# Neighbourhood-mixer scores as two fp32r passes over stacked high and low parts

## The diff under test

For the scores, the queries and keys are no longer kept as f32. From each projection block ACT makes the high parts and DVE the low parts:

- `c_q_hi[:, h]` holds the high part of head h's scaled query in both halves of the partitions; `c_q_lo[:, h]` has its low part in the head's own half and zeros in the other; `c_k[:, h]` has the key's high part in the head's own half and its low part in the other.
- The scores are two fp32r matmuls over 128 rows, `c_q_hi` with `c_k` and `c_q_lo` with `c_k`, accumulated in PSUM. The product of low with low is left out, as in the other split products.
- Every query block is now evicted by four ACT copies and then two DVE operations of 64 x 384, every key block by two ACT copies and then two DVE operations. DVE waits for ACT (`halved`), and the block's bank is free when DVE is done.
- The memset of `q` in the last part of "moe0" is gone. Two memsets of 64 x 768 on DVE stand at the start of phase "c"; TensorE waits for them before the first scores.
- The new arrays lie where the output weights were loaded. These now go to the place of `wo_lo`, over the split parts of the projection weights, and are split in place. So SP loads them only when the last projection block is done (`sp_projected`), during the attention of the last pair.
- Some small buffers move within the arena.

```diff
         with ExitStack() as shared:
+            shared.enter_context(nc.sbuf_tensor("below_c_q", [P, NT * D + 2 * DC * TOK + ARENA - DC * D], F32))
+            c_q_hi, c_q_lo, c_k = part("c_q_hi", 2, TOK), part("c_q_lo", 2, TOK), part("c_k", 2, TOK)
...
-                            last = pe.matmul(score_ps[:u.nq, j % 2, u.cols(i)], q(u, h), k(u, h), start=True, stop=True)
+                            passes = q(u, h) if k is None else [(q(u, h), k(u, h))]
+                            for m, (queries, keys) in enumerate(passes):
+                                last = pe.matmul(score_ps[:u.nq, j % 2, u.cols(i)], queries, keys, start=(m == 0), stop=(m == len(passes) - 1))
...
-            def copies(self):
-                out = [split_heads(lambda h, s=s: self.q[:, h, s:s + HALF], self.scale) for s in (0, HALF)]
-                out += [copy_to(self.k[:, s:s + HALF], cols(0, HALF)) for s in (0, HALF)]
-                return out
+            def hi_copies(self, act, n):
+                bank, s = proj_ps[:, n % 2], HALF * (n % 2)
+                own = [slice(h * HD, (h + 1) * HD) for h in range(2)]
+                for h in range(2):
+                    if n < 2:
+                        act.activation(c_q_hi[own[1 - h], h, s:s + HALF], bank[own[h], 0:HALF], ACT.Copy, scale=self.scale)
+                        last = act.activation(c_q_hi[own[h], h, s:s + HALF], bank[own[h], 0:HALF], ACT.Copy, scale=self.scale)
+                    else:
+                        last = act.activation(c_k[own[h], h, s:s + HALF], bank[own[h], 0:HALF], ACT.Copy)
+                last.then_inc(self.halved, 1)
+            def lo_copies(self, dve, n):
...
+                    if n < 2:
+                        last = dve.scalar_tensor_tensor(c_q_lo[own[h], h, s:s + HALF], bank[own[h], 0:HALF], self.scale,
+                                                        c_q_hi[own[h], h, s:s + HALF].bitcast(F32), ALU.mult, ALU.subtract)
+                    else:
+                        last = dve.tensor_tensor(c_k[own[1 - h], h, s:s + HALF], bank[own[h], 0:HALF],
+                                                 c_k[own[h], h, s:s + HALF].bitcast(F32), ALU.subtract)
+                last.then_inc(self.proj.dve_out if n % 2 else self.proj.act_out, 1)
...
+            def sp_projected(self, sp):
+                sp.wait_ge(self.proj.ready, after(6 * C_PAIRS - 1))
...
+            def scores(self, u, h):
+                keys = run_c(c_k[:, h], u.tiles[0], len(u.tiles))
+                return [(run_c(a[:, h], u.tile), keys) for a in (c_q_hi, c_q_lo)]
...
-            def dve_early(self, dve):
-                dve.memset(self.q, 0.0).then_inc(self.zeroed, 1)
...
+                dve.memset(c_q_lo[HD:P, 0].bitcast(F32), 0.0)
+                dve.memset(c_q_lo[0:HD, 1].bitcast(F32), 0.0).then_inc(self.zeroed, 1)
...
-                self.w = Carve(ARENA - DC * D)(DC, D)
+                self.w = Carve(C_PARTS_AT + DC * TOK if l else ARENA - DC * D)(DC, D)
...
-                    if t == NT - 1:
-                        dve.wait_ge(tail_added, after(2 * NT - 1))
-                        mix_c.dve_early(dve)
...
-                     "c": [mids[1].sp_weights, mix_c.sp], "mid1": [mids[1].sp],
+                     "c": [mix_c.sp, mix_c.sp_projected, mids[1].sp_weights], "mid1": [mids[1].sp],
```

More of the change, by code:

```diff
@@ L207, in program @@
             assert C_PARTS_AT + DC * TOK + DC * D <= ARENA - DC * D
+        with ExitStack() as shared:
+            shared.enter_context(nc.sbuf_tensor("below_c_q", [P, NT * D + 2 * DC * TOK + ARENA - DC * D], F32))
+            c_q_hi, c_q_lo, c_k = part("c_q_hi", 2, TOK), part("c_q_lo", 2, TOK), part("c_k", 2, TOK)
         with ExitStack() as shared:
@@ L1396, in pe_pair @@
                 v = lambda u, h, t: self.v[:u.kt, t, (2 * par + h) * HD:(2 * par + h + 1) * HD]
-                self.att.pe(pe, self.units, len(self.units) * pair, self.tiles * pair,
-                            lambda u, h: run_c(self.q[:, h], u.tile),
-                            lambda u, h: run_c(self.k, u.tiles[0], len(u.tiles)), v, self.o_sb, None if last else beside)
-                if v_next and not last:
+                self.att.pe(pe, self.units, len(self.units) * pair, self.tiles * pair, self.scores, None, v, self.o_sb, None if last else beside)
+                if not last:
                     self.proj.pe(pe, blocks, h0, first=4)
@@ L1411, in pe, with act_attend @@
                 self.pe_pair(pe, C_PAIRS // 2 - 1, 1, last=True)
+            def act_attend(self, act, c, par, middle=None, last=False):
+                pair, h0, n = 2 * c + par, 6 * c + (4 if par == 0 else 6), len(self.units)
+                beside = None if last else lambda d: self.act_one(act, pair + 1, h0, d)
+                self.att.act(act, self.units, n * pair, beside, middle)
+                if not last:
+                    self.act_one(act, pair + 1, h0, 2)
+                    self.act_one(act, pair + 1, h0, 3)
             def act_couple(self, act, c, last=False):
-                n = len(self.units)
                 act.wait_ge(self.proj.ready, after(12 * c + 7))
                 self.split_hi(act, 3 * c + 2, qk_hi)
-                self.att.act(act, self.units, n * 2 * c, self.proj.act_beside(act, self.copies(), 6 * c + 4),
-                             None if last else lambda: self.split_hi(act, 3 * c + 3, v_hi))
+                self.act_attend(act, c, 0, None if last else lambda: self.split_hi(act, 3 * c + 3, v_hi))
                 if last:
-                    self.att.act(act, self.units, n * (2 * c + 1))
+                    self.act_attend(act, c, 1, last=True)
                     return
@@ L1423, in act_couple @@
                 self.split_hi(act, 3 * c + 4, qk_hi)
-                copies = self.copies() + self.v_copies()
-                self.att.act(act, self.units, n * (2 * c + 1), self.proj.act_beside(act, copies, 6 * c + 6))
-                self.proj.out(act, 0, copies, 6 * c + 6, first=4)
+                self.act_attend(act, c, 1)
+                self.proj.out(act, 0, [None] * 4 + self.v_copies(), 6 * c + 6, first=4)
             def act(self, act):
-                act.wait_ge(self.zeroed, 1)
-                self.proj.out(act, 0, self.copies() + self.v_copies(), 0)
+                for n in range(4):
+                    self.act_one(act, 0, 0, n)
+                self.proj.out(act, 0, [None] * 4 + self.v_copies(), 0, first=4)
                 with act.Fori(0, C_PAIRS // 2 - 1) as c:
@@ L1433, in act, with dve_attend @@
                 self.act_couple(act, C_PAIRS // 2 - 1, last=True)
-            def dve_early(self, dve):
-                dve.memset(self.q, 0.0).then_inc(self.zeroed, 1)
-            def dve(self, dve):
-                dve.wait_ge(self.zeroed, 1)
-                n, copies = len(self.units), self.copies() + self.v_copies()
-                self.proj.out(dve, 1, copies, 0)
-                def attend(c, par, beside=None):
-                    pair = 2 * c + par
-                    dve.wait_ge(self.biased, after(pair))
-                    self.att.dve(dve, self.units, n * pair, self.tiles * pair, self.bias_of, self.att.normalised(self.o_sb),
-                                 lambda u: tokens_c(aT[:, pair], u.tile), beside)
-                with dve.Fori(0, C_PAIRS // 2 - 1) as c:
-                    attend(c, 0, self.proj.dve_beside(dve, copies, 6 * c + 4))
-                    attend(c, 1, self.proj.dve_beside(dve, copies, 6 * c + 6))
-                    self.proj.out(dve, 1, copies, 6 * c + 6, first=4)
-                c = C_PAIRS // 2 - 1
-                attend(c, 0, self.proj.dve_beside(dve, copies, 6 * c + 4))
-                attend(c, 1)
+            def dve_attend(self, dve, c, par, last=False):
+                pair, h0 = 2 * c + par, 6 * c + (4 if par == 0 else 6)
+                dve.wait_ge(self.biased, after(pair))
+                beside = None if last else lambda d: self.dve_one(dve, pair + 1, h0, d)
+                self.att.dve(dve, self.units, len(self.units) * pair, self.tiles * pair, self.bias_of, self.att.normalised(self.o_sb),
+                             lambda u: tokens_c(aT[:, pair], u.tile), beside)
@@ new lines, in dve @@
+            def dve(self, dve):
+                dve.memset(c_q_lo[HD:P, 0].bitcast(F32), 0.0)
+                dve.memset(c_q_lo[0:HD, 1].bitcast(F32), 0.0).then_inc(self.zeroed, 1)
+                for n in range(4):
+                    self.dve_one(dve, 0, 0, n)
+                self.proj.out(dve, 1, [None] * 4 + self.v_copies(), 0, first=4)
+                with dve.Fori(0, C_PAIRS // 2 - 1) as c:
+                    self.dve_attend(dve, c, 0)
+                    self.dve_attend(dve, c, 1)
+                    self.proj.out(dve, 1, [None] * 4 + self.v_copies(), 6 * c + 6, first=4)
+                self.dve_attend(dve, C_PAIRS // 2 - 1, 0)
+                self.dve_attend(dve, C_PAIRS // 2 - 1, 1, last=True)
```

19 lines of the change are left out of this document (15 added, 4 removed).

## The computation

```python
s = jnp.einsum('bjqhd,bwjchd->bhjqwc', qr, kr).astype(jnp.float32) * scale
s = jnp.where(mask, s + bias[None], NEG_INF)
p = jax.nn.softmax(...)          # over the window of keys
o = jnp.einsum('bhjqwc,bwjchd->bjqhd', p, vr)
```

## Where the time went without the edit

| | us |
|---|---|
| median of 3 runs | 2464.64 (2460.82 to 2466.93) |
| the profiled execution | 2460.91 |
| its span, first to last instruction | 2457.9 |
| PE busy in the span | 2240.3 (91%) |
| DVE, ACT, POOL busy | 1455.8, 1289.2, 345.7 |
| mean granted TensorE clock | 0.952 |

### Its profile

One profiled execution on the slowest core, in us unless ns is written; L12 is line 12 of the kernel. 1 busy time (PEld: TensorE's weight loads), 2 busy tenths in 40 slices (PEclk: granted clock), 3 DMA queues, 4 the chain that ended last, 5 costly groups with the idle time before them and its releaser, 6 DMA issues.

```text
span 2457.9 us, 33778 instructions
## 1 busy us (share of the span) xinstructions
PE 2240.3 (91%) x11932; PEld 1728.0 (70%) x11932; DVE 1455.8 (59%) x2051; ACT 1289.2 (52%) x1621; POOL 345.7 (14%) x254
## 2 busy tenths in 40 slices
PE   4998989998949999999997999999885999999997
PEld 3787876766836777777765887888773777777774
DVE  3223123444367888988884223222455988898886
ACT  4323143444235777677674325333424777767764
POOL 1000023000000222122203212221001122212210
PEclk9998989998969999999996999999987999999998
DMA  3311112000178999999982201010038999999994
GB/s 128 86 44 34 50 57 104 11 21 0 61 267 306 374 385 388 392 384 384 388 307 103 74 24 58 26 45 1 26 130 317 370 381 386 389 392 383 383 392 150
DMA packets 139596, 503.78 MB, mean 205 GB/s; under 512 B 14935, under 2 KB 23511, under 8 KB 136196
## 3 DMA queue, kind: packets, MB, share of 16 engines
q1 hardware_dynamic: 132580, 478.44, 50.8%
q0 software_dynamic: 6944, 24.38, 4.4%
HBM read 472.77 MB, written 31.52 MB: 205 GB/s over the span
## 4 chain that ended last, share of the span: by engine, by line
PE 74%; issue 10%; DVE 4%; ACT 3%; POOL 2%; SPq 1%; DMA 1%; POOLq 0%; DVEq 0%; ACTq 0%
PE proj_ps L1828 15%; PE pT_ps L1828 15%; PE score_ps L1828 14%; PE proj_ps L589 9%; PE proj_ps L1520 5%; PE o_ps L448 4%; PE score_ps L425 4%; PE proj_ps L579 3%; PE pT_ps L436 2%; SPq L1765 1%; POOL arena L1345 1%; PE o_ps L1837 1%; PE o_ps L1864 1%; DMA arena<-normed_rows,moe_gather_idx 1%; ACT arena L530 1%
## 5 line engine op out<-in xcount | busy, mean ns | idle before, releaser
L1814 DVE TENSOR_TENSOR w_lo<-arena,w_hi_more 128x2048 fp32r<-128x2048 f32 x192 | 430.9, 2286 | 118.6 <-ACT w_hi_more L1810 118.6
L1814 DVE TENSOR_TENSOR w_lo<-arena,w_hi 128x2048 fp32r<-128x2048 f32 x192 | 433.0, 2283 | 25.6 <-ACT w_hi L1810 19.7
L1810 ACT ACTIVATE w_hi<-arena 128x2048 fp32r<-128x2048 f32 x192 | 356.6, 1906 | 12.8 <-PE proj_ps L1828 11.3
L1810 ACT ACTIVATE w_hi_more<-arena 128x2048 fp32r<-128x2048 f32 x192 | 355.8, 1903 | 10.6 <-SPq L271 10.6
L603 ACT ACTIVATE arena<-proj_ps 128x512 f32<-128x512 f32 (+5 forms) x84 | 43.2, 514 | 324.3 <-PE proj_ps L589 280.2
L425 PE MATMUL score_ps<-arena 128*128 128x256 f32 (+6 forms) x576 | 164.5, 409 | 30.1 <-DVE arena L605 10.2
L448 PE MATMUL o_ps<-arena 128*128 128x64 f32 (+1 forms) x1360 | 160.5, 261 | 16.0 <-DVE arena L837 7.5
L522 ACT ACTIVATE arena<-pT_ps 128x512 f32<-128x512 f32 (+3 forms) x172 | 90.7, 527 | 152.8 <-PE pT_ps L436 152.2
L448 PEld LDWEIGHTS o_ps<-arena 128*128 128x128 f32 (+1 forms) x1360 | 147.7, 178 | 27.3 <-issue 15.8
L1828 PE MATMUL proj_ps<-w_lo,x_hi 128*96 128x512 f32 x512 | 161.5, 396 | 0.0
L1828 PE MATMUL pT_ps<-w_lo,h_hi 128*96 128x512 f32 x512 | 161.3, 396 | 0.0
(11 more groups left out here) (216 smaller groups left out, 4923.3 us busy)
## 6 DMA issues: line engine op xcount, KB each, us to landing
arena<-w_gate SPq DMA_DIRECT2D x128, 1024.0 KB, 8.2
arena<-w_up SPq DMA_DIRECT2D x128, 1024.0 KB, 8.1
arena<-w_down SPq DMA_DIRECT2D x128, 1024.0 KB, 6.6
aT<-w_a SPq DMA_DIRECT2D x12, 1024.0 KB, 4.9
arena<-w_c SPq DMA_DIRECT2D x12, 1024.0 KB, 5.0
arena<-w_out SPq DMA_DIRECT2D x2, 4096.0 KB, 16.5
residual_rows<-x SPq DMA_DIRECT2D x12, 512.0 KB, 2.7
normed_rows<-arena SPq DMA_DIRECT2D x12, 512.0 KB, 3.6
```

What stands on the lines that cost most here:

```text
L1810: act.activation(self.hi(run, i), self.raw[:, slot], ACT.Copy).then_inc(self.w_hi, 1)
L1814: dve.tensor_tensor(self.lo(run, i), self.raw[:, self.raw_slot(run, i)], self.hi(run, i).bitcast(F32), ALU.subtract).then_inc(self.w_lo, 1)
```

## Timing with the edit

Change in run time: +0.39%.

| | before | after |
|---|---|---|
| median of 10 runs each, us | 2462.33 (2458.54 to 2467.81) | 2472.72 (2468.70 to 2475.53) |
| ratio after to before | | 1.0039, 95% interval 1.0029 to 1.0050 |
| profiled execution; its span | 2460.91; 2457.9 | 2470.94; 2469.0 |
| mean granted clock | 0.952 | 0.944 |
| phase "c": first projection matmul to first output-projection matmul | 402.9 | 414.3 |

The change costs some 10 us, 0.39% (9.6 us by the ratio), where I had forecast -0.7. All of it lies in phase "c", which is 11.4 us longer. Outside it, the phase starts 1.3 us earlier, and what follows it took 713.6 us instead of 712.7; in all the traces of this document that stretch is between 712.7 and 715.9, so the 0.9 says nothing.

The account below looks back on a forecast made before the run. TensorE was taken to bound the attentions, except waits for the value weights' split in pairs 0, 2, 4. Attentions -10.5, evictions +4.8, memset -1.5 and clock +6.5 gave -0.7 us: 2463.9 us, range 2453 to 2473.

Parts of the forecast that it names:

- +6.5 us: TensorE's clock falling to 1.2 GHz after 7 places in the attentions: 6.5 us added, bounds 0 and 17.
- about 1.05 us: Price of a clock fall at the start of each of 4 odd pairs, together 4.2 us.
- 0.6 after each middle: Price of a clock fall in the middle of pairs 0, 2 and 4: 0.6 us each, together 1.8.
- upper bound of 17: Clock term's worst case: at 7 places the fall lasts 3 us into projection blocks too, which lose half of that.
- -10.5 + 4.8 - 1.5 = -7.2: Sum without the clock term: attention savings, longer evictions before odd pairs, and the removed memset, 7.2 us faster.
- Savings on TensorE: Shorter score matmuls in the attentions: 1.75 us saved a pair in pairs 1, 3, 5, 6 and 7.
- All gained before it turns into more waiting: Pairs 0, 2, 4: gains before the middle value-weight split become waiting; only 0.6 us a pair saved after it.
- Evictions: Last key block's eviction before pairs 1, 3, 5, 7 ends 1.2 us later: 4.8 us added in all.
- Memset: Removing it before phase "c" spares ACT's scaling of tile 4 a wait: 1.5 us saved, bounds 1.8 and 0.
- Output weights: Loaded later, during the last attention, with 24 us before their first reader: no cost expected.
- The clock holds: Rival: no clock falls in the attentions, 7.2 us faster, 2457.4 us; chance 0.22.
- The clock stays low: Rival: TensorE at 1.2 GHz through most of the attention, 23.8 us slower, 2488 us; chance 0.12.

Follow-up runs that it names:

- e1: The changed kernel plus unread matmuls ahead of attentions, behind second and third units' scores, and in the middles of pairs 0, 2, 4: 2456.9 us.
- e11: The changed kernel plus 18 unread matmuls only in the middles of pairs 0, 2 and 4: 2463.2 us.
- e2: The changed kernel with the value weights in their own buffer, so their split in the middle doesn't wait for the transfer: 2464.1 us.
- e10: The changed kernel with the value weights in their own buffer, split under the projection blocks, evictions released head by head, no unread matmuls: 2453.8 us.
- e8: The changed kernel with own value-weight buffer, split under the projection blocks, evictions released head by head, and unread matmuls around attention starts: 2449.0 us.
- e6: The changed kernel with ACT signalling after each head, so DVE subtracts the first while ACT copies the second: 2472.1 us.

## Afterwards

### Why the prediction was wrong

**The step that failed** is the size of "+6.5 us" for TensorE's clock. It was to fall at 7 places, the starts of the four odd pairs and the middles of pairs 0, 2 and 4. It fell at seven: the starts of pairs 1, 3, 5 and 7, the middles of 2 and 4, and the start of pair 0 instead of its middle. The 0.5 us of pair 6 did not come. What a fall costs I had wrong: "about 1.05 us" at a start and "0.6 after each middle", from a fall that I let last "some 3 to 7 us" and end inside the attention. By the windows the falls lasted from 3.4 to 10.3 us. Set against e1, those at the starts of pairs 1, 3, 5 and 7 cost 1.8, 3.5, 1.2 and 1.5 us, and those in the middles 4.3 and 4.2; that of pair 0 cost nothing that can be seen (18.75 us against 19.5). About half of the 4.3 and 4.2 was in the projection blocks, where TensorE has no idle time and every matmul counts. That case stood only in the upper bound of 17, which was near the truth. I had also priced scores and transposes alone, and the value products slow down too (1.12 us for six in place of 0.85). The term measures 15.3 us (e1 against after, known to some 4 us; 15.1 by phase "c"). By the ratios the miss is 10.3 us (+9.6 for -0.7), and 8.8 of it is this term.

What I had read the falls from was off too, so that they came is partly luck. I forecast "about 1.0 busy of 4.0" ahead of a fall, as in the earlier trace rows, and about 3 us of standing still in the middles. These are the 4.0 us around the pause ahead of pair 1 and around that in the middle of pair 2, after the change:

```profile
core 0: us, PE busy (x) PEld busy (x) DVE busy (x) ACT busy (x) POOL busy (x), PEclk, DMA share, GB/s
1417.40:1421.40 4.00, 1.77 (x10) 1.39 (x9) 1.34 (x3) 2.58 (x3) 0.00 (x0) 1.00 0.00 0
1489.10:1493.10 4.00, 1.76 (x17) 1.52 (x17) 1.31 (x7) 2.85 (x6) 0.83 (x1) 1.00 0.14 59
```

TensorE was busy 1.8 us in each and the clock fell behind them; the pauses in the middles were 2.24 and 2.29 us, and ACT waited 1.15 and 1.20 us for the value weights there, not 2.5.

**With the clock held** the rest of the sum stands. It said -10.5 + 4.8 - 1.5 = -7.2; e1 is at -0.23%, -5.7 us (-8.6 to -2.7). By parts, in e1 against before: attentions -10.3 (forecast -10.5), pauses +5.5, of which 0.9 is the fillers' (forecast +4.8), start of the phase -1.1 (forecast -1.5). Not in the sum were the first projection, 0.7 longer, and the other blocks, 0.4 together.

- **Savings on TensorE.** "1.75 us" a pair: 1.95 in pairs 1, 3 and 5 and 1.88 in pair 6 (e1 against before); 11.2 us from PV(0) to block 0 in pair 6, forecast 11.5. The pass is not 0.18 twice but 0.26 + 0.18, and it did no harm, since the normalising loop set the pace as I had read.
- **Pairs 0, 2, 4.** "All gained before it turns into more waiting": 2.24 us of idleness in the middle for 1.23 (pair 2) and 2.29 for 1.38 (pair 4). Right, and worse: with fillers in that idleness (e11) the clock held.
- **Evictions.** "+4.8": +4.7. Nothing queued behind them was late.
- **Memset.** "-1.5": 1.6 from ACT's tile to the first matmul, but 0.9 of it is lost again in the first projection block, where the clock rises later. My sum had no clock term there. **Output weights.** "Nothing": nothing.
- **Rivals.** "The clock holds" is what e1 shows, but not what the change does. "The clock stays low" (+23.8) had the right direction: it was to decide "once the clock costs over 14.6 us", and the clock cost 15.3. I gave it 0.12 because I had priced it as staying low through most of the attention, 31.0 us in all; seven falls of 3 to 10 us cost half of that and still cross the line.
- **Slips in the working.** The chances of "slower" add up to 0.17, not 0.15, and so "same" to 0.58; and the bounds of TensorE's saving a pair come to 2.4 and 3.4 from the terms given, not 2.2 and 3.6. Neither moves the forecast.

The Trainium skill, TensorE: Matmul & The Clock Gate, section HAM oscillation, ties a fall to one pause longer than any in these attentions. These traces don't agree: the clock fell after single pauses of 2.23 and 2.24 us in the changed kernel and of 0.97 us in e2. The section behind it on the same page, "A second HAM failure mode", has it oscillate with frequent short idle times between groups of matmuls. That agrees with the starts of pairs 0 and 2 in e10, where the pause was the old 1.43 us with a second one of 0.75 to 0.78 us idle 2 us behind it, and the clock of the attention was 0.81 and 0.90.

**What stays open.** The same code, with the same pauses, kept its clock in one pair and lost it in the next (in the changed kernel the start of pair 2 kept it, that of pair 0 didn't; in e10 pair 4 kept it, pairs 0 and 2 didn't). What decides between them was not measured, and no kernel was traced twice. So which pair falls can't be forecast from these runs, only that with longer or more pauses more of them do.

### What to carry to other kernels

A thinner step on the busiest engine isn't free if the engine then waits for the same neighbours: ask how busy it will be in the microseconds around each wait, and where a wait grows or the work around it thins, price a fall at a quarter to two fifths of its length in an attention like this one, and at half of it in dense blocks behind it. Before crediting a saving, take away the waits that it will run into: here moving one split to ScalarE's idle time, a shorter pause and 180 unread matmuls turned +10 us into -14, of which 3.4 the move also gives the kernel before.

### What the runs showed of the hardware that I had not expected

- Unread matmuls of 256 columns, 0.12 us each, shortened the kernel: the 180 of them in e8 are worth 6.4 us (ratios 0.9967 without, 0.9941 with).
- The first of two fp32r passes behind f32 transposes takes 0.26 us to the next start, the second 0.18, for the same 384 columns.
- ACT and DVE reading the same PSUM bank at the same time, each its own 64 partitions and for 0.4 us together, took their usual times: 0.99 us for two copies and 1.12 for two subtractions (e6), against 0.98 and 1.13 one after the other.
